# A decoder layer on 8 cores: other places for the own tokens' projections, two norms' sums and FFN 2's last down sums

**Trace summary.** The page is one execution under the profiler, slowest core; times in us unless marked ns, Lnnn a source line. Parts: engine busy times, 40 slices in busy tenths (PEclk is TensorE's granted clock), DMA queues, the critical chain, the costliest instruction groups (busy, mean ns, idle before and its releaser), DMA issues. The chain is left out here.

```text
span 1080.2 us, 12805 instructions; the slowest of 8 cores (1069.1 to 1080.2 us)
## 1 busy us (share of the span) xinstructions
PE 1052.7 (97%) x4994; PEld 869.6 (81%) x4994; DVE 683.0 (63%) x864; ACT 430.0 (40%) x613; POOL 171.6 (16%) x118
## 2 busy tenths in 40 slices
PE   8999999999999999999999999999999999989996
PEld 7788888888888888888888888787888775968885
DVE  5777666666566566666565655976422544689995
ACT  6742414223231314233231404641312354578885
POOL 0001222222211122222220002851000000000000
PEclk9999999999999999999999999989989999999998
DMA  9101111212020211112120604103352124399991
GB/s 266 48 20 59 59 59 39 78 39 70 29 69 29 74 44 59 59 40 78 39 59 20 195 1 137 39 20 97 123 157 98 59 66 154 128 328 337 322 348 57
DMA packets 32972, 108.12 MB, mean 100 GB/s; under 512 B 3704, under 2 KB 3984, under 8 KB 32656
## 3 DMA queue, kind: packets, MB, share of 16 engines
q1 hardware_dynamic: 32768, 107.25, 31.1%
q10 hardware_dynamic: 144, 0.05, 0.0%
HBM read 106.76 MB, written 0.52 MB: 99 GB/s over the span
## 5 line engine op out<-in xcount | busy, mean ns | idle before, releaser
L1176 DVE TENSOR_TENSOR fT<-fT,PS 128x512 f32<-128x512 f32 x160 | 107.3, 684 | 74.3 <-PE PS L911 74.2
L911 PE MATMUL PS<-h_hi,w_hi 128*128 128x512 f32 x320 | 124.6, 389 | 0.2 <-DVE h_lo L971 0.2
L911 PE MATMUL PS<-h_lo,w_hi 128*128 128x512 f32 x320 | 124.5, 389 | 0.0
L911 PE MATMUL PS<-h_hi,w_lo 128*128 128x512 f32 x320 | 124.5, 389 | 0.0
L537 DVE TENSOR_TENSOR w_lo<-w_raw,w_hi 128x1024 fp32r<-128x1024 f32 (+1 forms) x73 | 87.2, 1198 | 52.5 <-ACT w_hi L532 52.3
L879 PE MATMUL PS<-u_hi,w_hi 128*128 128x512 f32 x272 | 105.8, 389 | 0.0
L879 PE MATMUL PS<-u_lo,w_hi 128*128 128x512 f32 x272 | 105.8, 389 | 0.0
L879 PE MATMUL PS<-u_hi,w_lo 128*128 128x512 f32 x272 | 105.8, 389 | 0.0
L550 POOL TENSOR_TENSOR s_a<-w_raw 128x512 f32<-128x512 f32 x17 | 30.8, 1810 | 442.1 <-DMA w_raw<-in_weights 274.1
L532 ACT ACTIVATE w_hi<-s_a 128x1024 fp32r<-128x1024 f32 x17 | 18.0, 1061 | 184.3 <-PE PS L911 166.8
L879 PE MATMUL PS<-c,w_hi 128*128 128x512 f32 x272 | 83.7, 389 | 0.0
(11 more groups left out here) (339 smaller groups left out, 2299.8 us busy)
## 6 DMA issues: line engine op xcount, KB each, us to landing
w_raw<-in_weights SPq DMA_DIRECT2D x110, 512.0 KB, 4.0
w_more<-in_weights SPq DMA_DIRECT2D x64, 512.0 KB, 13.4
fT<-in_xt SPq DMA_DIRECT2D x8, 512.0 KB, 14.2
xT<-in_xt SPq DMA_DIRECT2D x8, 512.0 KB, 8.6
w<-in_cmp_w SPq DMA_DIRECT2D x16, 256.0 KB, 3.2
early_gains<-in_early_gains SPq DMA_DIRECT2D x1, 1536.0 KB, 12.8
late_gains<-in_late_gains SPq DMA_DIRECT2D x1, 1024.0 KB, 11.4
out<-h_tok SPq DMA_DIRECT2D x2, 256.0 KB, 2.1
```

What stands on the lines that cost most here:

```text
L911: mm = pe_.matmul(PS[:, bank, :], a, b, start=(c == 0 and s == 0), stop=(c == 1 and s == 2))
L1176: dve.tensor_tensor(half(fT, m, h), half(fT, m, h), src, ALU.add).then_inc(f_kept, 1)
```

**Timings so far.**

| what | value |
|---|---|
| time, median of 3 | 1080.42 us (1079.09 to 1080.78) |
| the profiled execution's own time | 1081.93 us |
| its span (slowest core) | 1080.2 us; cores 1069.1 to 1080.2 |
| TensorE busy | 1052.7 us, 97% |
| VectorE, ScalarE, GpSimd busy | 63%, 40%, 16% |
| one ScalarE rounding of a unit, one VectorE rest (L469, L473), 790 to 797 us | 1.06 us, 1.22 us |
| a unit's load, issue to landing (median) | 4.0 us |
| start to start of matmuls with 512 columns, 724 to 736 us | 0.227 us |
| the same right after 740 us | 0.43 us |
| longest waits of TensorE from 680 us on | VectorE fT L610 4.7 us (2 times), ScalarE h_tok L1253 2.2 us |

**Computes.**

```python
h = x
h = h + 0.5 * rmsnorm(swiglu(rmsnorm(h, g1), wg, wu, wd), g1p)      # FFN 1
u = rmsnorm(h, mix_pre_g)
q, kc, vc, ks, vs, kw, vw, gate, gq, gk, gv, gdown, gog = split(u @ w_in)
o_nsa = nsa(q, kc, vc, ks, vs, kw, vw, gate, compression weights)   # q and gate: own tokens only
o_gla = gla(gq, gk, gv, log_sigmoid(gdown @ gate_up + bias)) ; o_gla = rmsnorm(o_gla) * silu(gog)
h = h + rmsnorm(concat(rmsnorm(o_nsa), o_gla) @ w_out)
h = h + 0.5 * rmsnorm(swiglu(rmsnorm(h, g2), wg2, wu2, wd2), g2p)   # FFN 2, own tokens only
h = h + rmsnorm((p @ ple_proj) * sigmoid(h @ ple_gate))
```

**Change tried.** The own tokens' projections q, gq and gog are no tiles of their own any more for TensorE: each is summed in slices of one weight unit, and slice j follows a tile of all tokens (SLICES). Units are loaded, rounded and placed in another order (IN_ORDER, IN_SLOT, ROUND_AT), tiles get other banks, the compression products other places, and qT and gqT now follow the last tok tile, gv 7 is the last tile. The sums and rows of norms 4 and 3 go behind later chunks. In FFN 2's last down product bank 4 is finished ahead of bank 5, and squares and gains follow bank by bank. The diff, cut to its core:

```diff
@@ -100,10 +100,20 @@
 BOTH = ["ks", "kw", "gk0", "gk1", "kc", "vc"]
-V_TILES = [(n, h) for h in range(2) for n in BOTH] + [(n, 0) for n in ("gq", "q")] + [("h", 0), ("h", 1)] + \
-          [("tok", 0), ("tok", 1), ("qT", 0), ("gqT", 0)] + [("tok", t) for t in range(2, NT)] + [("gv", t) for t in range(NT)] + [("gog", 0)]
+V_TILES = [(n, h) for h in range(2) for n in BOTH] + [("h", 0), ("h", 1)] + [("tok", t) for t in range(6)] + [("q", 0)] + \
+          [("tok", 6), ("tok", 7), ("gq", 0), ("qT", 0), ("gqT", 0)] + [("gv", t) for t in range(7)] + [("gog", 0), ("gv", 7)]
+SLICES = {("tok", 2): ("q", 0), ("tok", 3): ("q", 1), ("tok", 4): ("q", 2), ("tok", 5): ("q", 3), ("tok", 6): ("gq", 0), ("tok", 7): ("gq", 1),
+          ("gv", 3): ("gog", 0), ("gv", 4): ("gog", 1), ("gv", 5): ("gog", 2), ("gv", 6): ("gog", 3)}
+SLICE_AT = {x: i + 1 for i, x in enumerate([x for x in SLICES.values() if x not in (("q", 3), ("gq", 1), ("gog", 3))])}
 V_AT = {x: v for v, x in enumerate(V_TILES)}
-V_BANKS = [v % 6 for v in range(V_AT["gv", 0])] + [t % 3 for t in range(NT)] + [2]
+V_BANKS = {V_AT[n, h]: (6 * h + i) % 6 for h in range(2) for i, n in enumerate(BOTH)}
+V_BANKS.update({V_AT["h", i]: i for i in range(2)})
+V_BANKS.update({V_AT["tok", t]: (2 + t) % 5 for t in range(NT)})
+V_BANKS.update({V_AT["gv", t]: t % 3 for t in range(NT)})
+V_BANKS.update({V_AT["q", 0]: 5, V_AT["gq", 0]: 5, V_AT["qT", 0]: 0, V_AT["gqT", 0]: 1, V_AT["gog", 0]: 3})
...
+IN_ORDER = list(zip(BOTH, range(6))) + [("tok0", 0), ("tok1", 1), ("tok2", 2), ("tok3", 3)] + \
+           [("q0", 4), ("q1", 5), ("q2", 4), ("q3", 5), ("gq0", 4), ("gq1", 5)] + \
+           [("gv0", 4), ("gv1", 0), ("gv2", 1), ("gv3", 2), ("gog0", 5), ("gog1", 3), ("gog2", 5), ("gog3", 3)]
+IN_PLACE = {UNIT_OF[n]: U_IN + i for i, (n, _) in enumerate(IN_ORDER)}
+IN_SLOT = {UNIT_OF[n]: slot for n, slot in IN_ORDER}
+assert sorted(IN_PLACE) == list(range(U_IN, U_OUT))
...
 def rounded(u):
-    return len(SPLITS) + u - U_IN + 1
...
+def w_slot(u):
+    return IN_SLOT.get(u, u % SLOTS)
 ROUND_AT = {}
-for _u in range(U_IN, UNIT_OF["gv3"]):
-    ROUND_AT.setdefault(last_tile(_u), []).append(_u + SLOTS)
+for _tile, _names in ((("ks", 1), ["tok0"]), (("kw", 1), ["tok1"]), (("gk0", 1), ["tok2"]), (("gk1", 1), ["tok3"]), (("kc", 1), ["q0"]),
+                      (("vc", 1), ["q1"]), (("tok", 2), ["q2"]), (("tok", 3), ["q3"]), (("tok", 4), ["gq0"]), (("q", 0), ["gq1"]),
+                      (("tok", 6), ["gv0"]), (("tok", 7), ["gv1", "gv2", "gv3"]), (("gq", 0), ["gog0", "gog1"]), (("gv", 3), ["gog2"]),
+                      (("gv", 4), ["gog3"])):
+    ROUND_AT[V_AT[_tile]] = [UNIT_OF[n] for n in _names]
+ROUND_AT[V_AT["gv", 7]] = [U_OUT]
...
@@ -1319,28 +1335,26 @@
             sp.dma_start(w2[:, :, :], A["cmp_w2"]).then_inc(small_loaded, 16)
             sp.dma_start(neg_tile[:, :], A["neg_tile"]).then_inc(small_loaded, 16)
             sp.dma_start(has_cmp[:, :], A["has_cmp"]).then_inc(small_loaded, 16)
-            for u in range(U_IN + SLOTS, UNIT_OF["tok3"]):
-                sp_load(sp, u)
+            for n, _ in IN_ORDER[SLOTS:14]:
+                sp_load(sp, UNIT_OF[n])
             sp.wait_ge(kv_biased, 8)
             load_w1(sp, 0)
             load_w1(sp, 1)
-            sp_load(sp, UNIT_OF["tok3"])
+            sp_load(sp, UNIT_OF["gq0"])
             load_w1(sp, 2)
-            load_w1(sp, 3)
-            for u in range(UNIT_OF["gv0"], UNIT_OF["gv3"]):
-                sp_load(sp, u)
-            load_w1(sp, 4)
-            sp_load(sp, UNIT_OF["gv3"])
-            load_w1(sp, 5)
-            sp_load(sp, UNIT_OF["gog0"])
-            for i in range(6, NW1 + 2):
+            for i, n in enumerate(("gq1", "gv0", "gv1", "gv2", "gv3", "gog0")):
+                sp_load(sp, UNIT_OF[n])
+                load_w1(sp, 3 + i)
+            sp_load(sp, UNIT_OF["gog1"])
+            load_w1(sp, 9)
+            sp_load(sp, UNIT_OF["gog2"])
+            sp_load(sp, UNIT_OF["gog3"])
+            load_w1(sp, 10)
+            sp_load(sp, U_OUT)
+            for i in range(11, 2 * NW1):
                 load_w1(sp, i)
-            for u in range(UNIT_OF["gog1"], U_OUT):
-                sp_load(sp, u)
-            for i in range(NW1 + 2, 2 * NW1):
-                load_w1(sp, i)
-            for u in range(U_OUT, RAW_MORE):
+            for u in range(U_OUT + 1, RAW_MORE):
...
                 for u in ROUND_AT.get(v, ()):
-                    act_round(act, u, (v_ready, v + 1))
+                    behind = SLICES.get(V_TILES[v])
+                    act_round(act, u, (slice_done, SLICE_AT[behind]) if behind in SLICE_AT else (v_ready, v + 1))
                 if V_TILES[v] == ("gv", 1):
                     act.wait_ge(gx_ready, 4)
@@ -1487,14 +1502,14 @@
                     act.activation(gb_, gb_, ACT.Exp, scale=-1.0).then_inc(g_act, 1)
                     act.wait_ge(g_act, 2)
                     act.activation(gb_, gb_, ACT.Ln, bias=1.0).then_inc(g_act, 1)
-                if V_TILES[v] in (("tok", NT - 1), ("gv", 4)):
-                    n = 0 if V_TILES[v][0] == "tok" else 1
+                if V_TILES[v] in (("gqT", 0), ("gv", 4)):
+                    n = 0 if V_TILES[v][0] == "gqT" else 1
                     act.wait_ge(w1_used, NW1 * (n + 1))
                     act.activation(hid_rows[0:N_CMP, n, :], PS[0:N_CMP, CMP_BANK + n, 0:P], ACT.Silu).then_inc(hid_silu, 1)
                 if V_TILES[v] == ("gv", 5):
                     act.wait_ge(small_loaded, 64)
                     act.activation(neg_tileb[:, :], neg_tile[:, :], ACT.Copy).then_inc(mask_rounded, 1)
-                    act.wait_ge(v_dve, owner_rank(V_AT["tok", NT - 1]))
+                    act.wait_ge(*bank_emptied(V_AT["tok", NT - 1]))
...
                     if before is not None:
                         before(k)
-                    weights = [x[:, unit % SLOTS, k * P:(k + 1) * P] for x in (w_hi, w_lo)]
+                    weights = [x[:, w_slot(unit), k * P:(k + 1) * P] for x in (w_hi, w_lo)]
                     for s, (a, b) in enumerate(passes(weights, [x[:, k, lo:lo + w] for x in (u_hi, u_lo)])):
                         mm = pe_.matmul(dst, a, b, start=(k == 0 and s == 0), stop=(k == KC - 1 and s == 2))
                 return mm
-            NORMS_AT = {(1, 4): lambda: pe_sum_up(pe_, 4), (1, 7): lambda: pe_sum_up(pe_, 3),
-                        (2, 2): lambda: pe_row(pe_, 4), (2, 3): lambda: pe_row(pe_, 3),
+            NORMS_AT = {(2, 5): lambda: pe_sum_up(pe_, 4), (3, 2): lambda: pe_sum_up(pe_, 3),
+                        (3, 3): lambda: pe_row(pe_, 4), (3, 5): lambda: pe_row(pe_, 3),
...
                 return before
-            def token_tile(dst, name, t, c0, c1, width, chunks=2):
-                for k in range(KC):
+            def token_tile(dst, name, t, c0, c1, width, chunks=2, ks=range(KC)):
+                for k in ks:
                     unit, kk = UNIT_OF[name + str(k // chunks)], k % chunks
                     if kk == 0:
                         pe_.wait_ge(lo_ready, rounded(unit))
                     x = [y[:, k, t * P:(t + 1) * P] for y in (u_hi, u_lo)]
-                    w = [y[:, unit % SLOTS, kk * width + c0:kk * width + c1] for y in (w_hi, w_lo)]
+                    w = [y[:, w_slot(unit), kk * width + c0:kk * width + c1] for y in (w_hi, w_lo)]
                     for s, (a, b) in enumerate(passes(x, w)):
                         mm = pe_.matmul(dst, a, b, start=(k == 0 and s == 0), stop=(k == KC - 1 and s == 2))
                 return mm
...
                 pe_.matmul(PS[:, GPRE_BANKS[j], :], gup[:, pair * P:(pair + 1) * P], gdT[:, h * HALF:(h + 1) * HALF],
                            start=True, stop=True).then_inc(gpre_ready, 1)
+            def slice_of(name, j):
+                v = V_AT[name, 0]
+                if j == 0:
+                    bank_free(pe_, v)
+                if (name, j) == ("gog", 0):
+                    pe_.wait_ge(gx_ready, 4)
+                chunks = UNIT // WIDTH[name]
+                mm = token_tile(PS[:, V_BANKS[v], 0:WIDTH[name]], name, NT - 1, 0, WIDTH[name], WIDTH[name], chunks,
+                                range(chunks * j, chunks * (j + 1)))
+                if j == KC // chunks - 1:
+                    mm.then_inc(v_ready, 1)
+                else:
+                    mm.then_inc(slice_done, 1)
             for v in range(len(V_TILES)):
...
+                if name in ("q", "gq", "gog"):
+                    continue
                 bank_free(pe_, v)
                 if v == 4:
...
                     mm = feature_tile(PS[:, V_BANKS[v], 0:w], UNIT_OF[name], lo, w, before_chunk(v))
-                elif name in ("q", "gq"):
-                    w = WIDTH[name]
-                    mm = token_tile(PS[:, V_BANKS[v], 0:w], name, NT - 1, 0, w, w, UNIT // w)
                 elif name in ("qT", "gqT"):
                     n, at0 = (HEADS, 0) if name == "qT" else (PAIRS, HEADS)
...
                 else:
```

(66 more changed lines are left out.)

**Predicted.** The prediction took TensorE to bound the kernel and summed its waits: 1 - 5.5 + 7 + 2.2 + 0.3 = +5 us. It forecast 1085.2 us, range 1079 to 1090.

**Effect.** Slower: a run takes 2.4% more time than it did.

The changed kernel is slower. In its first timing it took 1105.62 us (median of 4, 1098.34 to 1114.33) beside 1080.6 us of the kernel before, ratio 1.024 (95% interval 1.0131 to 1.0349); timed a second time, 1105.55 us beside 1086.72 us, ratio 1.0153 (1.0099 to 1.0208). These are 1098.34, 1100.63, 1100.97 and 1105.44 us for the changed kernel, 1081.9 us (median of 8) and 1083.6 us (median of 9) for the kernel before in the two jobs.

What follows compares the result with a forecast made beforehand.

Steps and rivals of the forecast that it cites:

- the norms' +1 us: Norms in the first tiles: norm 4's wait goes, but norm 5 comes about 1.1 us later; net +1 us.
- the -5.5 us that the projections were to gain: Own tokens' projections: the 2.25 us wait for h_tok goes, with the half clock behind it, together 5.5 us.
- norm 4's wait is gone: Norms: norm 4's sum, placed four chunks and half a short tile later, no longer makes TensorE wait 2.76 us.
- the forecast's 716.2: Norms: norm 3's row, behind chunk (3, 5) at 0.227 us a matmul, ends near 716.2 us.
- The cost forecast at +7 us: Projections: ScalarE empties qT about 5 us after TensorE wants gv 0; with a slow clock behind it, 7 us.
- The border, forecast +2.2 us: Border of the blocks: the last unit is rounded behind the last tile by ScalarE, then VectorE; +2.2 us.
- FFN 2's end, forecast 0 to +0.4 us: FFN 2's end: squares start behind ScalarE's table load, so bank 4's earlier end buys nothing; 0 to +0.4 us.
- The five terms: Whole kernel: norms 1, projections -5.5 and 7, border 2.2, FFN 2's end 0.3; sum +5 us.

**Why the prediction had the direction and the main waits, but less than half of the size.**

The forecast was 1085.2 us (1079 to 1090), slower with a chance of 0.63. Measured were 1105.6 us. The fastest four of the changed kernel's eight runs lie at 1098 to 1105 us, which is also outside the range. Two steps of the sum failed: the norms' +1 us, and the -5.5 us that the projections were to gain.

**The main cause.** Three groups of waits of TensorE that the new order makes: for the rests of two units in the first tiles, gk0's (3.7 us), which VectorE makes behind norm 4's last addition, and kc's (5.1 us), which it makes behind the residual that norm 3's late row releases (the first twelve tiles take 84.9 us in place of 78.7 us, mean of 8 cores); for qT ahead of gv 0 (7.2 us, and the lower clock behind it); and at the blocks' border (3.3 us in place of 1.0). With the norms' sums and rows back at the earlier chunks, the units gog0 and gog1 rounded behind qT, and the output projection's first unit rounded in the second block, the kernel took 1083.4 us, beside 1083.6 us of the kernel before and 1101.0 and 1105.4 us of the changed one.

**The first step that failed: "norm 4's wait is gone", net +1 us for the norms; measured +7.6 us on the slowest core and +6.2 us in the mean of 8.** The forecast put norm 4's sum behind five more chunks (it said four) and half a short tile, and let TensorE run on at full clock. It did not ask what the tile between, gk0, needs: VectorE makes the rest of its unit right behind the last addition of the same sum, so the wait of 2.8 us came back as one of 3.7 us at the next tile. With it came back the lower clock that the kernel before has behind its 2.8 us (0.43 us from matmul to matmul, to 712 us in both), and the first four of the 13 chunks of gk0 and gk1 that now stand ahead of norm 3's row ran in it: the row started at 720.80 us and not near 715.2, as the forecast had it. All that hangs on the row came 6.8 us later, and TensorE met this first at kc's unit (5.1 us), a second wait that the forecast didn't have, and only then at norm 5's sum (1.8 us and not 9). The mechanism, row, residual, norm 5, was right; its start was off, and kc's unit was missing from it. The changed kernel with gk0's rest made ahead of the sum's end shows the start: the row starts at 715.29 us, 0.1 us from the forecast's 716.2 less the row's own 1.05, and the first twelve tiles take 78.9 us against 78.7 before (mean of 8 cores), where the forecast had +1. The 5.1 us at kc's unit stay there.

**The second step that failed: the 5.5 us to be gained in the projections.** Forecast at +1.5 us net, they are +7.3 us less 2.2 of the border, so about +5.1 us, on the slowest core, and about +7.2 us in the mean of 8 cores. The cost forecast at +7 us held in its mechanism: ScalarE rounds gog0 and gog1 before it empties qT, and gv 0 waits for qT's bank. The wait was 7.2 us and not 5, because gog1's load was not on hand 4.0 us after its issue, but 6.4 us (824.07 to 830.47 us), with loads of compression weights and of another unit issued around it. Rounding these two units one tile later cut the wait to 0.5 us, the way from the twelve tiles to the border by 7.4 us in the mean of 8 cores, and the time by about 6 us. The gain that was to stand against it, 5.5 us for the wait for h_tok and its lower clock, did not show: with all three causes taken out, the way from the twelve tiles to the border takes 111.4 us against 110.7 us before, in the mean of 8 cores. The 5.5 us were read on the slowest core (2.2 us of wait), but of the 8 cores only one other had a wait of over 1 us there, three had none, and the mean was 0.85 us. In the kernel before the slowest core takes 115.7 us for this stretch, the others 108.4 to 113.0.

**The border, forecast +2.2 us, was +2.2 us** (3.25 against 1.04, read from the timelines). A unit rounded behind the last tile adds ScalarE's and VectorE's passes in full. What it brought beside that was not in the sum: the 16 transposes behind it took 3.29 us in place of 1.94, at a lower clock.

**FFN 2's end, forecast 0 to +0.4 us, was -0.3 us** (from the first filler product to the transposes of h_tok 3.6 us in place of 3.9). ScalarE's table load still ends after bank 4, as forecast, so finishing bank 4 earlier buys nearly nothing. The five terms add up to the forecast's +5 us, which from 1080.42 us gives 1085.4 and not 1085.2; that changes nothing.

**The order within an engine.** The Trainium skill, "PSUM — Partial Sum Buffer", section "Engine vs sequencer instructions", says that ScalarE's and VectorE's queues are strictly first in, first out. The trace agrees: ScalarE had qT's 0.58 us of work ready from about 825 us on and did it at 831.43, behind two waits for loads, and VectorE held gk0's rest, whose high part was there at 691.2 us, until 703.87.

**The lower clock.** Behind waits of 3.7, 5.1 and 7.2 us the matmuls with 512 columns start 0.43 us apart, and later 0.227 us: the two levels, 1.2 and 2.4 GHz. By the Trainium skill, "TensorE: Matmul & The Clock Gate", section "Wait — 56ns, not 53.3ns?", they are 426.7 and 215.7 ns apart; the trace agrees at the lower level and is 5% slower at the upper one. The forecast's 716.2 us for the row takes the upper level all the way. Measured, 13 of the matmuls ahead of the row ran 0.2 us longer each, 2.6 us in all. The wait ahead of them was 3.7 us in place of the 0.4 us with gk0's rest made earlier. Less 0.4 us by which that kernel began its tiles later, these are the 5.5 us between the two rows (720.80 and 715.29 us).

**What to carry to other kernels.**

When a wait is moved behind other work, check every input of that work: the engine that was late is often the one that feeds the next tile as well, and then the wait only changes its name. Each engine walks one list in order, so ahead of emptying a bank that TensorE will want put nothing that can wait for a load, and put nothing behind the last tile of a block that could be done in the next. A value that others wait for (here a norm's row) can be worth being early even where TensorE stops for it: 2.8 us of waiting ahead of it were cheaper than the 6.8 us by which its late place held up everything behind. And look at a wait on all cores before you bank on its end: the one for h_tok was 3.0 us on one core and none on three.

**What was not expected of the hardware.**

The granted clock has a third value beside 0.5 and 1. Windows of the changed kernel with the norms back, core 4, late in attention and in FFN 2:
```profile
950.00:960.00 10.00, 8.49 (x40) 6.90 (x39) 7.62 (x12) 7.08 (x10) 0.00 (x0) 1.00 0.99 280
960.00:970.00 10.00, 8.66 (x36) 6.62 (x35) 8.06 (x13) 4.76 (x10) 0.00 (x0) 0.82 1.01 325
970.00:980.00 10.00, 10.00 (x40) 8.20 (x39) 8.85 (x10) 9.94 (x13) 0.00 (x0) 0.81 0.99 337
```
From 960 us to 1090 us cores 4 and 5 are granted 0.81, while core 0, with the same work, has 1.00 from 980 to 1040 us; spans 1099.4 and 1099.4 against 1089.8 us. The Trainium skill, "TensorE: Matmul & The Clock Gate", section "Seeing it yourself", tells of a peak-current limiter that takes a whole die to 13/16 (81.2%) of the clock once three of its cores run dense matmuls. The value agrees; the extent doesn't, as two of the die's four cores were at it and the other two had mean clocks of 0.980 and 0.989. What sets it off, and whether the changed kernel meets it more often, is open.
